# One engine program for the whole kernel in place of four parts closed by barriers

## The diff under test

The four blocks become one, in which each engine runs one program through all four parts. Semaphores are taken from one program-wide list, each is used in one part alone, and all 138 (one, `placed`, is new) are cleared once, after the block. Where a part needs something of an earlier one, its engines wait for it by name: TensorE enters *attn* after the last queries are kept, enters *samp* after its weights are in, and takes up the gathered keys after the prompt's last tile is normalised; SyncE, TensorE and VectorE enter *merge* when the samples' attention is kept, SyncE also when it is stored; ScalarE enters *merge* when the first band is loaded. The sample part's `ps_r` is moved to the front of its PSUM tiles. The bodies of the engine programs are otherwise the same, less one indentation:

```diff
-    @contextmanager
-    def round(self):
-        with self.nc.Block() as block:
-            yield block
+    def clear(self):
         for s in self.sems:
             self.nc.gpsimd.sem_clear(s)
         self.nc.all_engine_barrier()
...
+        c.queries_kept, c.first_weights, c.weights_spread, c.positions_placed = q_kept, w_first, iw_out, placed
+        c.norm_stored = [(stored[s], 48 * ((N + 1 - s) // 2)) for s in range(2)] + [(leads, 32)]
-        with m.round() as block:
+        block = program.block
...
+        c.prompt_done, c.rest_waits = (normalised, NT), [(rest_stored[s], 16 * ((plan.stores0[-1] + 1 - s) // 2))
+                                                         for s in range(2)]
+            c.weight_waits = [(w_in[s], 32 * ((len(loads) + 1 - s) // 2 - 1)) for s in range(2)]
...
         def _(act):
+            act.wait_ge(c.positions_placed, 1)
+            for sem, count in c.norm_stored:
+                act.wait_ge(sem, count)
+            act.wait_ge(c.weights_spread, 16 * DB)
...
         def _(dve):
+            for sem, count in c.norm_stored:
+                dve.wait_ge(sem, count)
+            dve.wait_ge(c.weights_spread, 16 * DB)
...
         def _(pe):
+            pe.wait_ge(c.queries_kept, 8)
+            pe.wait_ge(c.first_weights, 32)
...
+        ps_r = m.psum("ps_r", [P, 2, 512])
         ps_t = m.psum("ps_t", [P, 2, 4, P])
         ps_i = m.psum("ps_i", [P, 2, 512])
         ps_s = m.psum("ps_s", [P, 2, 512])
-        ps_r = m.psum("ps_r", [P, 2, 512])
...
+        c.samples_done, c.samples_out, c.first_bands = (att_kept, PAIRS), (att_out, 16 * NKV), (first_in, 16 * (NKV + 2))
...
-                sp.wait_ge(att_out, 16 * NKV)
-                sp.wait_ge(first_in, 16 * (NKV + 2))
             def _(pool):
+            pool.wait_ge(*c.prompt_done)
...
+            for sem, count in c.weight_waits:
+                pe.wait_ge(sem, count)
                 project_rest(0, RESTS[0])
+            pe.wait_ge(*c.prompt_done)
                 turn_idx(0)
...
+            act.wait_ge(*c.prompt_done)
                 for half in range(2):
                     act.dma_start(iw_rows[half * 64:half * 64 + 64, :],
...
+            for sem, count in c.rest_waits:
+                act.wait_ge(sem, count)
                 keep_rest(0, RESTS[0])
...
+            sp.wait_ge(*c.samples_done)
+            sp.wait_ge(*c.samples_out)
                 load_gate_a(0)
                 load_conv(0)
...
+            pe.wait_ge(*c.samples_done)
+            pe.wait_ge(*c.first_bands)
                 up(0, 0)
...
+            act.wait_ge(*c.first_bands)
                 gate_attention(0)
...
+            dve.wait_ge(*c.samples_done)
+            dve.wait_ge(*c.first_bands)
                 gate(0)
...
-        stage_tokens(nc, early, a)
-        stage_merge(nc, early, a)
+        with nc.Block() as block:
+            program = Program(nc, ctx, block)
+            c = Named()
+            c.early = early
+            stage_tokens(nc, c, a, program)
+            stage_merge(nc, c, a, program)
+        program.clear()
```

More of the change, by code:

```diff
@@ new lines, in stage_norm, with _, load, store @@
+        block = program.block
+        @block.sync
+        def _(sp):
+            def load(t):
+                if t >= XBUF:
+                    sp.wait_ge(normed, t - XBUF + 1)
+                sp.dma_start(x_in[0:rows(t), t % XBUF, :], x_of(t)).then_inc(x_ready[t % XBUF], 16)
+            def store(t):
+                s, n = t % 2, rows(t)
+                sp.wait_ge(evacuated, t + 1)
+                ko, vo, io = outs_of(t)
+                sp.dma_start(ko, kv[0:n, s, 0:P]).then_inc(stored[s], 16)
+                sp.dma_start(vo, kv[0:n, s, P:2 * P]).then_inc(stored[s], 16)
+                sp.dma_start(io, ik[0:n, s, 0, :]).then_inc(stored[s], 16)
+            load(0)
+            sp.dma_start(gain[:], a["norm_gain"][0:1, :].to_broadcast([P, D])).then_inc(gain_in, 16)
+            load(1)
+            sp.dma_start(wk[:, :, 0:KVW], win[:, :, O_K:O_K + KVW]).then_inc(wk_in, 16)
+            sp.dma_start(wk[:, :, KVW:KEYED], win[:, :, O_IK:O_IK + IKW]).then_inc(wk_in, 16)
+            load(2)
+            load(3)
+            for k in range(N + 2):
+                if at(k) and at(k + XBUF):
+                    load(k + XBUF)
+                if k == 4:
+                    sp.dma_start(w_q[0], win[:, :, O_IQ:O_IQ + NI * ID]).then_inc(w_idx_in, 16)
+                if 6 <= k < 6 + G:
+                    g = k - 6
+                    for half in range(NKV):
+                        col = O_Q + half * G * HD + g * HD
+                        sp.dma_start(w_q[1][:, :, g * P + half * HD:g * P + (half + 1) * HD],
+                                     win[:, :, col:col + HD]).then_inc(w_att_in, 16)
+                if k == 9:
+                    for q in range(QT):
+                        sp.dma_start(table[q::QT, :], a["page_table"].rearrange("b j -> j b"),
+                                     allow_slow_non_contiguous=True).then_inc(tabled, 16)
+                if k == 10:
+                    sp.wait_ge(zeroed, 1)
+                    for g in (R_C, R_U):
+                        sp.dma_start(rest_out[g].rearrange("n p t -> p n t")[:, :, 0:LEAD],
+                                     zeros[:].rearrange("p (n t) -> p n t", t=LEAD)).then_inc(leads, 16)
+                if at(k - 2):
+                    store(k - 2)
+            sp.wait_ge(evacuated, N)
+            for b in range(DB):
+                sp.dma_start(a["iw_scratch"][b].rearrange("h t -> t h"), iws[b * DT:(b + 1) * DT, :],
+                             allow_slow_non_contiguous=True).then_inc(iw_out, 16)
+            sp.wait_ge(normed, N)
+            for n in range(2):
+                sp.dma_start(c.w_rest[:, n], win[:, :, O_IQ + n * P:O_IQ + (n + 1) * P]).then_inc(w_first, 16)
+            for s in range(2):
+                sp.wait_ge(stored[s], 48 * ((N + 1 - s) // 2))
+            sp.wait_ge(leads, 32)
+            sp.wait_ge(tabled, 16 * QT)
+            sp.wait_ge(w_first, 32)
+            sp.wait_ge(iw_out, 16 * DB)
@@ new lines, in _ @@
+        @block.gpsimd
+        def _(pool):
+            nc.gpsimd.memset(c.ident[:], 0.0).then_inc(cleared, 1)
+            pool.wait_ge(cleared, 1)
+            nc.gpsimd.affine_select(out=c.ident[:], in_=c.ident[:], compare_op=ALU.not_equal, fill=1.0,
+                                    base=0, pattern=[[-1, P]], channel_multiplier=1).then_inc(ident_made, 1)
+            nc.gpsimd.iota(keys, [[1, S]], base=P - S, channel_multiplier=-1).then_inc(iotas, 1)
+            nc.gpsimd.iota(quarter[:, 0:1], [[0, 1]], base=0, channel_multiplier=1).then_inc(iotas, 1)
@@ new lines, in _, with square, root, keep @@
+        @block.scalar
+        def _(act):
+            o = Chain(act, own_act)
+            def square(t):
+                s, n = t % XBUF, rows(t)
+                act.wait_ge(x_ready[s], 16 * (t // XBUF + 1))
+                if t >= XBUF:
+                    act.wait_ge(normed, t - XBUF + 1)
+                o.done(nc.scalar.activation(junk[0:n, :], x_in[0:n, s, :], ACT.Square,
+                                            accum_out=st[0:n, s, 0:1]))
+                nc.scalar.activation(st[0:n, s, 5:6], st[0:n, s, 0:1], ACT.Copy).then_inc(squared, 1)
+            def root(t):
+                act.wait_ge(meaned, t + 1)
+                nc.scalar.activation(st[0:rows(t), t % XBUF, 2:3], st[0:rows(t), t % XBUF, 1:2], ACT.Sqrt
+                                     ).then_inc(rooted, 1)
+            def keep(t):
+                act.wait_ge(turned, t + 1)
+                nc.scalar.activation(xnT_of(t), ps_t[:, t % 2, :, 0:rows(t)], ACT.Copy).then_inc(kept, 1)
+            def keep_keys(t):
+                k_to, ik_to = ((c.kT[:, t * P:(t + 1) * P], c.ikT[:, t * P:(t + 1) * P]) if t < NT else
+                               (c.ksT[:], c.iksT[:]))
+                act.wait_ge(k_turned, t + 1)
+                nc.scalar.activation(k_to, ps_kt[:, t % 2, 0, 0:rows(t)], ACT.Copy)
+                nc.scalar.activation(ik_to, ps_kt[:, t % 2, 1, 0:rows(t)], ACT.Copy).then_inc(k_kept, 1)
+            for k in range(N + 4):
+                if at(k):
+                    square(k)
+                if at(k - 1):
+                    root(k - 1)
+                if at(k - 2):
+                    keep(k - 2)
+                if at(k - 4):
+                    keep_keys(k - 4)
+            def keep_queries(g):
+                act.wait_ge(q_done, g + 1)
+                t0 = TOPK if g < 4 else 0
+                nc.scalar.activation(c.qT[:, 0, g // 4, g % 4, t0:BAND], ps_q[:, g % 4, t0:BAND], ACT.Copy,
+                                     scale=1.0 if g < 4 else c.q_scale[:, g - 4:g - 3]).then_inc(q_kept, 1)
+            def keep_sampled(kind):
+                act.wait_ge(s_done, kind + 1)
+                nc.scalar.activation(s_rows[:, kind, :], ps_kv[0:ST, kind, :], ACT.Copy).then_inc(s_kept, 1)
```

(289 more changed lines are left out.)

2142 lines of the change are left out of this document (885 added, 1257 removed).

## What the kernel has to compute

```python
xn = rmsnorm(x, norm_gain)
h = xn @ w_in                        # split by columns into cb cc cu cz q k v az iq ik iw gc ga
conv_y = short_conv(cc * cu)         # causal, three taps
y_conv = cb * conv_y * silu(cz)
sel = top_k(sum_h iw * relu(iq_h . ik), 256)     # causal indexer, 256 keys of a query
y_attn = softmax_over_sel(q . k / 8 - slope_h * distance) @ v * silu(az)
m = sigmoid(gc) * (y_conv @ w_up_conv) + sigmoid(ga) * (y_attn @ w_up_attn)
y = rmsnorm(x + m @ w_out, final_gain)
# returned: y, and the new k, v, ik and conv rows of the prompt and of the samples
```

## Where the time went without the edit

| | |
|---|---|
| time, median of 3 runs | 2823.1 us (2822.14 to 2827.76) |
| profiled execution, first to last instruction | 2824.9 us |
| TensorE matmuls busy | 2636.3 us (93%) |
| VectorE busy | 1928.2 us (68%) |
| ScalarE busy | 831.6 us (29%) |
| GpSimd busy | 49.9 us (2%) |
| mean granted TensorE clock | 0.980 of full speed |

### One profiled run, no edit

The page is one execution under the profiler, slowest core; times in us unless marked ns, Lnnn a source line. Parts: engine busy times, 40 slices in busy tenths (PEclk is TensorE's granted clock), DMA queues, the critical chain, the costliest instruction groups (busy, mean ns, idle before and its releaser), DMA issues. The chain is left out here.

```text
span 2824.9 us, 31203 instructions
## 1 busy us (share of the span) xinstructions
PE 2636.3 (93%) x11618; PEld 1449.9 (51%) x11618; DVE 1928.2 (68%) x3926; ACT 831.6 (29%) x1365; POOL 49.9 (2%) x66
## 2 busy tenths in 40 slices
PE   7999999999999999999999988989999769999988
PEld 5634444444544445454545544544555446676653
DVE  4307899996887989897989999228994014454442
ACT  4222233322333232323242422422121442321210
POOL 0000000000000000000000000010000200000000
PEclk9999999999999999999999999999999889999999
DMA  7211111111111111110101100042324849453309
GB/s 207 56 23 48 44 50 34 35 48 35 37 38 37 45 28 43 31 44 27 47 23 36 34 30 21 17 157 83 109 102 123 243 169 313 165 170 105 131 30 31
DMA packets 212151, 215.31 MB, mean 76 GB/s; under 512 B 76192, under 2 KB 198688, under 8 KB 208352
## 3 DMA queue, kind: packets, MB, share of 16 engines
q1 hardware_dynamic: 204384, 153.13, 19.6%
q0 software_dynamic: 7072, 60.18, 6.9%
q10 hardware_dynamic: 544, 0.00, 0.0%
HBM read 157.56 MB, written 55.72 MB: 76 GB/s over the span
## 5 line engine op out<-in xcount | busy, mean ns | idle before, releaser
L859 PE MATMUL attn_ps_r<-xnT,early 128*128 128x424 f32 (+2 forms) x2544 | 1022.3, 542 | 29.5 <-ACT early L701 18.3
L859 PEld LDWEIGHTS attn_ps_r<-xnT,early 128*128 128x128 f32 x2544 | 456.6, 191 | 454.2 <-issue 444.8
L115 DVE TENSOR_SCALAR_CACHE_REDUCE early<-early 128x384 uint8<-128x384 f32 (+13 forms) x462 | 681.8, 1476 | 11.5
L720 ACT ACTIVATE attn_probT<-attn_ps_p 128x512 f32<-128x512 f32 (+1 forms) x288 | 151.5, 571 | 412.5 <-PE attn_ps_p L904 412.2
L1164 PE MATMUL samp_ps_r<-xnT,early 128*128 128x424 f32 (+1 forms) x720 | 260.5, 525 | 6.3 <-PEq L89 6.2
L1722 PE MATMUL merge_ps_y<-merge_w_out,merge_merged 128*128 128x512 f32 (+1 forms) x544 | 235.0, 592 | 1.2 <-DVE merge_merged L1851 1.2
L1164 PEld LDWEIGHTS samp_ps_r<-xnT,early 128*128 128x128 f32 x720 | 138.3, 193 | 126.2 <-issue 125.2
L780 DVE SCALAR_TENSOR_TENSOR early<-attn_relu,early 128x512 f32<-128x512 f32 (+3 forms) x266 | 182.1, 685 | 30.2 <-ACT attn_relu L737 2.5
L701 ACT ACTIVATE early<-attn_ps_r 128x424 f32<-128x424 f32 (+1 forms) x135 | 70.5, 522 | 444.8 <-PE attn_ps_r L859 443.2
L889 PE MATMUL attn_ps_s<-kT,qT 64*128 64x512 f32 (+3 forms) x640 | 160.4, 582 | 33.3 <-DVE early L813 27.6
L918 PEld LDWEIGHTS attn_ps_o<-attn_probT,v 128*64 128x64 f32 x2176 | 118.9, 140 | 101.0 <-issue 58.5
(11 more groups left out here) (240 smaller groups left out, 2296.6 us busy)
## 6 DMA issues: line engine op xcount, KB each, us to landing
rest_t<-early SPq DMA_DIRECT2D x144, 212.0 KB, 2.0
early<-in_w_in SPq DMA_DIRECT2D x102, 256.0 KB, 3.4
early<-in_x_prompt SPq DMA_DIRECT2D x16, 512.0 KB, 3.9
merge_x<-in_x_prompt SPq DMA_DIRECT2D x8, 1024.0 KB, 5.1
out_y_prompt<-merge_y POOLq DMA_DIRECT2D x16, 512.0 KB, 4.7
rest_t<-early SPq DMA_DIRECT2D x36, 208.0 KB, 2.1
merge_ga<-rest_t SPq DMA_DIRECT2D x7, 1024.0 KB, 10.8
merge_gc<-rest_t SPq DMA_DIRECT2D x7, 1024.0 KB, 9.2
```

The lines of the kernel that those rows point to most:

```text
L115: self.v.done(self.nc.vector.tensor_scalar(self.hits, self.x, limit, None, op, ALU.add, accum_out=self.count))
L720: nc.scalar.activation(probT[:, weigh % 2, :, 0:n], ps_p[:, entry % 2, :, 0:n], ACT.Copy).then_inc(turned_kept, 1)
L859: ins = nc.tensor.matmul(ps_r[:, 0:width], w_rest[:, n % 2, k, :], c.xnT[:, k, t0:t0 + width], start=(k == 0), stop=(k == KC - 1))
```

## Forecast, written ahead of the run

TensorE was taken to bound the kernel on both sides of each border (93% busy). Gains of 5.8, 8.2 and 1.3 us less 6.5 us at the end made 8.8 us, hence 2814.3 us, range 2807.5 to 2820.0.

## Timing with the edit

New time over old: 0.9969, so close to no change.

The changed kernel took 2817.8 us (median of 7 runs, 2815.1 to 2818.3) against 2826.8 us of the kernel before beside it (2822.1 to 2827.8): a ratio of 0.9969, 95% interval 0.9958 to 0.998, so 0.3% faster. A later comparison on one chip gave 2815.4 us against 2824.9 us, ratio 0.9968 (0.9956 to 0.998). The profiled span fell from 2824.9 to 2814.3 us.

What follows compares the result with a forecast made beforehand.

Steps and rivals of the forecast that it cites:

- The border into the prompt's attention: Entry of attn: about 3.0 us of TensorE's 3.77 us pause go, plus 2.8 us from full clock; together 5.8 us.
- the pause costs clock too: Entry of attn: TensorE ran 8.2 us at clock 0.66 after its pause; without the pause 1.00 expected, another 2.8 us.
- The border into the sample part: Entry of samp: TensorE could gain 8.6 us, but the gathered keys limit this to about 8.2 us.
- TensorE's head start and the gathers both count: Entry of samp: filler products need only their weights, so TensorE could gain 8.6 us; the gathers limit it to 8.2.
- The step on when the gathers land: Entry of samp: gathers land 4.7 us earlier, near 1873.8 us; TensorE would need them at 1873.5.
- The border into the last part: Entry of merge: loads 3.4 us earlier, 2.1 us lost to reduced clock after a pause of about 7; net 1.3 us.
- The end: Closing of the kernel: clearing 138 semaphores in place of 36, at 0.07 us each, estimated 6.5 us more.
- The sum: Whole kernel: 5.8 + 8.2 + 1.3 - 6.5 = 8.8 us less, giving 2814.3 us.
- a way to no gain: Clock stays low entering attn and samp, gathers alone set samp's start (4.7 us), clearing takes 7.5 us: about 2821.6 us.

## Review

### Why the prediction was right

The main cause is at the border between the prompt's attention and the sample part. There TensorE used to stand 6.17 us at a barrier while the last tile was normalised and stored and 20 semaphores were cleared, and then ran 8.5 us at a granted clock of 0.71. Now it goes straight on into products whose weights are loaded already, at 1.00, and reaches the gathered keys 8.5 us sooner. Made to wait there for that store, with everything else as changed, the kernel took 2824.0 us, a ratio of 0.9999 to the kernel before: without this head start nothing is gained. The three borders gave back 15.2 us together. With the barriers kept and only the clears moved to the end, they gave back 6.7, less than the 7.5 us more that the end then took. The other 8.4 us come from opening the barriers: 0.7, 7.7 and 0.1 us, in the order of the borders.

- **The border into the prompt's attention: about 5.8 us forecast, 5.6 measured.** The pause fell from 3.77 to 0.78 us, and the first 16 products took 7.1 us at a clock of 1.00 in place of 9.9 in a stretch that began at 0.66. That the pause costs clock too was right: with TensorE held 3.66 us by repeated copies, and no new block, the clock fell to 0.62 again, and the products took 8.8 us. In the kernel before, the weight loads behind the pause start 0.85 us apart up to 179.6 us and 0.43 us apart from 180.2 us on. The notes called the Trainium skill say on the page "TensorE: Matmul & The Clock Gate", section "What's actually happening", that the lower of the two levels (1.2 and 2.4 GHz) is the default and that activity lifts it; the trace agrees, with half the rate after the pause and the full one some microseconds on. The same section of the Trainium skill also calls the number of slow products run-variable; the 8.8 and 9.9 us, behind pauses of nearly the same length, fit that, but are one run each of two kernels. The forecast's price was right, but most of it was the clears': with the barriers kept and only the clears moved to the end, the pause was 1.51 us, the clock 1.00, and 4.9 of the 5.6 us were there already.
- **The border into the sample part: 8.2 us forecast, 8.5 measured.** That TensorE's head start and the gathers both count was right. The head start is needed (above), and the gathers bound it closely: started 2.8 us later, they made TensorE wait 2.24 us and the kernel took 2819.4 us beside 2815.4. The step on when the gathers land was off. It let them come 4.7 us earlier, with the end of the barrier, and so 0.3 us after TensorE would need them. Measured from the last product of the prompt's part, the first gather is issued 6.1 us earlier (2.9 us behind it in place of 9.0), since in the kernel before GpSimd issued it only 1.8 us after the barrier and now does so 0.4 us after its wait is met. With the barriers kept and only the clears moved it was 0.9 us; what sets this delay, no run shows. The trace after has no wait for the keys.
- **The border into the last part: 1.3 us forecast, 1.0 measured.** The loads start 3.9 us sooner against the last copy of the sample part (3.4 forecast), the pause ahead of the second product grew from 3.31 to 6.15 us (about 7 forecast), and the products behind it now take 2.8 us longer, at 0.61 (2.1 forecast). Most of the gain is taken back by the clock, as forecast. What is left is the clears' again: with the barriers kept and only the clears moved, 0.9 of the 1.0 us were there.
- **The end: 6.5 us more forecast, 7.5 measured.** This term was sized too small: 138 clears took 10.0 us, 0.073 each, and 36 had taken 2.5. The forecast's own price of 0.07 us, for 102 clears more, gives 7.1; it put 6.5 without saying why. With one range instruction in place of the 138, the clear took 0.79 us and the kernel 2808.8 us.
- **The sum: 8.8 us forecast.** The medians differ by 9.0 us, but the four places sum to 7.6; so a part of the agreement is chance. The time itself came out at 2817.8 us, 3.5 above the 2814.3 forecast, since the kernel before took 2826.8 us in that comparison and the forecast started from 2823.1. Of what lies outside the four places, the 1.6 us in the sample part sit in one stretch, which ran at a granted clock of 0.91 in the kernel before, after a wait of 1.0 us that both kernels have, and at 1.00 in the kernel after; the kernel before, then the kernel after, in the windows of that stretch (us, TensorE busy (products), granted clock, DMA share, GB/s):

```profile
1922.00:1942.00 20.00, 18.78 (x98) 0.91 0.53 211
```

```profile
1907.60:1927.60 20.00, 18.78 (x102) 1.00 0.54 214
```

Whether the change brings that about is open: the clock fell there in both kernels with barriers, but also in the two in which TensorE was held at one border, and it did not in a second profile of the changed kernel. In those two the sample part as a whole took 438.5 and 438.4 us all the same, no longer than the 438.7 of the changed kernel (440.3 before). The other stretches differ by about 1 us each, and no cause was found for them.

The forecast also named a way to no gain: the clock stays low at both entries though the pauses shrink, the gathers alone set the start of the sample part, and the clears cost 7.5 us. Only the last came about; the clock was 1.00 at both entries.

What the change did not save is the clearing. Its 137 clears took 9.8 us before, with every engine waiting, and 138 take 10.0 us now, with every engine waiting. With the barriers put back and the clears left at the end the kernel took 2826.9 us, against 2823.9 of the kernel before beside it: what the clears give back at the borders, they take at the end.

### What to carry to other kernels

Judge a barrier by what the bounding engine could do while the others finish: where it has work whose inputs are already there (the filler products here), a named wait returned the pause and the lower clock behind it, 7.7 us beyond what moving the clears gave; where its next step depends on the last queries, or on the last store and new loads, the named wait returned 0.7 and 0.1 us. Moving clears from one place where all engines wait to another gained nothing here (6.7 us given back, 7.5 taken); one range instruction cleared all 138 semaphores in 0.79 us in place of 10.0. When a wait is opened, look at the next one behind it: the second product of the last part lost to the clock most of what its earlier loads had won.

### What the runs showed of the hardware

The length of a pause did not alone decide whether the clock fell behind it: after 1.51 us (barriers without clears) and 3.31 us (ahead of the second product of the last part, before) the granted clock was 1.00, after 2.24 us (late gathers) 0.83 over ten microseconds, and after one and the same wait of 1.0 us it was 0.91 over twenty microseconds in the kernel before and 1.00 in the kernel after. GpSimd's clear of one semaphore is recorded with 44 ns but one follows another only every 73 ns; a clear of a range of 138 is recorded with 786 ns, under 6 ns a semaphore.
